# The input projection of a hybrid layer: plain 32-bit matmuls in place of three products of rounded halves, and a ring of three weight chunks

## The chip, the cores and the metric

The kernel runs on one core of one Trainium2 chip. The metric is the time of one execution in microseconds, as the median of the timed runs. The profiler recorded one execution of the kernel before.

## The reference

The program is one hybrid layer for 1024 prompt tokens and 64 sample tokens (8 sequences of 8), all in 32-bit floats, with model width 1024:

```python
xn = rmsnorm(x, norm_mix)
z = xn @ w_in                      # (1088, 1024) @ (1024, 6416)
gq, gk, gv, gg, glr, sq, sk, sv, gate_a, gate_b = split(z)
log_a = log_sigmoid(glr @ gla_w_decay + gla_b_decay) / 16
o_a = gated linear attention(gq, gk, gv, log_a) ... * silu(gg)
o_b = windowed attention with sinks(sq, sk, sv)
h = x + (sigmoid(gate_a) * (o_a @ w_branch_a) + sigmoid(gate_b) * (o_b @ w_branch_b)) @ w_out
h = h + peer_ffn(rmsnorm(h, norm_ffn))   # 8 heads choose 16 of 16384 experts each, rows gathered
y = rmsnorm(h, norm_final)
```

The change lies in `z = xn @ w_in` alone (and in the small product `glr @ gla_w_decay` by the split of its columns).

## The kernel before

Three stages run one after the other, each in a block of its own, with a barrier between: `project_stage` (norm, `z`, the decay sums), `mix_stage` (both attentions and the branch products) and `peer_stage` (the output product and the experts). Results pass from one to the next through DRAM (`z_tok`, `z_feat`, `z_kv`, `z_kT`, `z_b`, `merged`).

`project_stage` works with the 1088 tokens as 9 tiles (the last has 64 tokens and is padded to 128) and with the weights as 13 chunks: one small chunk of 272 columns (rank 16, 128 keys, 128 values), 8 token chunks of 512 columns (values and gates, results with tokens on the partitions) and 4 feature chunks of 512 columns (queries and keys, results with features on the partitions).

Each operand of a product is split: ScalarE writes a rounded copy of type float32r (`xh` at L216 for x, `wh` at L223 for a weight chunk), VectorE subtracts it from the original (`xl` at L317, `wl` at L309), and TensorE adds three products into one bank, high by high, high by low and low by high (L373 to L375). The helper `product` does so for 8 k-steps, so 24 matmuls make one result of up to 128 x 512. Three PSUM banks and three staging buffers (`SLOTS`) take turns; ScalarE copies each result out, with its activation, in `take` (L229) and issues its store.

The order on TensorE: for each tile, transposes of the normed tile (L396), and then the keys-and-values product of the tile before (256 columns). Next, with `GROUPS` of 512, 512 and 64 tokens, three products for the transposed keys and three for the rank-16 rows. Then 8 token chunks of 9 products; ahead of each of the first four stand three small decay matmuls (L419, 16 partitions deep), whose results VectorE and ScalarE turn into `z_b`. Last, 4 feature chunks, each with 4 blocks of 128 features, and in each block one product for each group. Behind each chunk TensorE waits for its own last matmul and counts up `chunk_used`.

SP loads: the constants, then the x tiles into three buffers (tile t waits for normed tile t - 3), with the small chunk behind tile 0. There is one raw buffer for weight chunks, `w`; SP loads chunk c + 1 into it when the low half of chunk c is made, while the halves have two buffers each.

Of the kernel before, what the change touches and what calls it, by code (L numbers as in the profile page):

```python
# [20 lines left out]
F32 = mybir.dt.float32  # L21
# [6 lines left out]
P = 128  # L28
# [64 lines left out]
GROUPS = [(0, BANK), (BANK, BANK), (2 * BANK, NSAMP)]  # L93
# [5 lines left out]
def project_stage(nc, sem, x_dram, g_mix_dram, w_big_dram, w_small_dram, w_decay_dram, b_decay_dram,  # L99
                  z_tok, z_feat, z_kv, z_kT, z_b):  # L100

    SLOTS = 3
    TOK_CHUNKS, FEAT_CHUNKS = 8, 4  # L110
    NT = TILES + 1
# [3 lines left out]
    with ExitStack() as ctx:  # L115
# [36 lines left out]
        xh_ready = sem("j_xh_ready")  # L152
        xl_ready = sem("j_xl_ready")
        w_in = sem("j_w_in")
        wh_ready = sem("j_wh_ready")
        wl_ready = sem("j_wl_ready")
# [11 lines left out]
        tick = sem("tick")  # L168
# [5 lines left out]
        @block.sync  # L174
        def _(sp):
            sp.dma_start(g_mix[:, :], g_mix_dram.to_broadcast([P, D])).then_inc(consts, 16)
            sp.dma_start(w_decay[:, :], w_decay_dram).then_inc(consts, 16)
            sp.dma_start(b_decay[:, :], b_decay_dram).then_inc(consts, 16)
            for t in range(NT):
                wait(sp, xn_ready, t - 2)  # L180
                sp.dma_start(x[0:n_of(t), t % 3, :], x_dram[t * P:t * P + n_of(t), :]).then_inc(x_in[t % 3], 16)
                if t == 0:
                    sp.dma_start(w[:, 0:KT * SMALL], w_small_dram.rearrange("p k n -> p (k n)")).then_inc(w_in, 16)
            sp.wait_ge(wl_ready, 1)
            sp.dma_start(w[:, :], w_big_dram[0]).then_inc(w_in, 16)
            with sp.Fori(1, TOK_CHUNKS + FEAT_CHUNKS) as c:
                wait_alone(sp, wl_ready, c + 1, tick)
                sp.dma_start(w[:, :], w_big_dram[bass.ds(c, 1), :, :].rearrange("o p n -> p (o n)")).then_inc(w_in, 16)

        @block.gpsimd  # L190
        def _(pool):
# [9 lines left out]
            for half in (xh, xl):  # L201
                pool.memset(half[:, :, TOK:PAD].bitcast(F32), 0.0).then_inc(made, 1)
# [6 lines left out]
        def _(act):  # L209
            act.wait_ge(made, 5)  # L210

            def transposed(t):
                n = n_of(t)
                for i in range(2):
                    act.wait_ge(xnT_ps, 2 * t + i + 1)
                    act.activation(xh[:, 4 * i:4 * i + 4, t * P:t * P + n], t_ps[i][:, :, 0:n],  # L216
                                   ACT.Copy).then_inc(xh_ready, 1)

            def high(c, s, width=KT * CHUNK):

                act.wait_ge(w_in, 16 * (c + 1))
                wait(act, chunk_used, c - 1)
                act.activation(wh[:, s, 0:width], w[:, 0:width], ACT.Copy).then_inc(wh_ready, 1)  # L223
# [13 lines left out]
            for t in range(NT):  # L237
# [10 lines left out]
                if t == 1:  # L248
                    high(0, 0, KT * SMALL)
# [6 lines left out]
            def tokens(c, func):  # L256
                for t in range(NT):
                    take(NS + c * NT + t, t % SLOTS, USES + c * (NT // SLOTS) + t // SLOTS, n_of(t), CHUNK, func,
                         z_tok[t * P:t * P + n_of(t), bass.ds(c * CHUNK, CHUNK)])
# [11 lines left out]
            high(1, 1)  # L271
# [7 lines left out]

            high(2, 0)  # L280
            for c in range(GLA_HEADS):
                decay(c)
                tokens(c, ACT.Copy if c < 2 else ACT.Silu)
                high(c + 3, (c + 1) % 2)
            with act.Fori(2, TOK_CHUNKS // 2) as i:
                for s in range(2):
                    tokens(2 * i + s, ACT.Sigmoid)
                    high(2 * i + s + 3, (s + 1) % 2)
            base, uses = NS + TOK_CHUNKS * NT, USES + TOK_CHUNKS * NT // SLOTS
            for c in range(FEAT_CHUNKS):  # L290
                for b in range(CHUNK // P):
                    for g, (g0, gn) in enumerate(GROUPS):
                        take(base + c * NF + b * 3 + g, g, uses + c * 4 + b, P, gn, ACT.Copy,
                             z_feat[bass.ds(c * 4 + b, 1), :, g0:g0 + gn].rearrange("o p n -> p (o n)"))
                if c + 2 < FEAT_CHUNKS:
                    high(TOK_CHUNKS + c + 3, (c + 1) % 2)
# [5 lines left out]
        def _(dve):  # L302
            chain = Chain(dve, vstep)
            dve.wait_ge(consts, 48)

            def split(c, s, width=KT * CHUNK):

                dve.wait_ge(wh_ready, c + 1)
                dve.tensor_tensor(wl[:, s, 0:width], w[:, 0:width], wh[:, s, 0:width].bitcast(F32), ALU.subtract  # L309
                                  ).then_inc(wl_ready, 1)  # L310

            def low_half(t):
                n = n_of(t)
                for i in range(2):
                    dve.wait_ge(xh_ready, 2 * t + i + 1)
                    cols = slice(t * P, t * P + n)
                    dve.tensor_tensor(xl[:, 4 * i:4 * i + 4, cols], t_ps[i][:, :, 0:n],  # L317
                                      xh[:, 4 * i:4 * i + 4, cols].bitcast(F32), ALU.subtract).then_inc(xl_ready, 1)

            for t in range(NT):  # L320
# [8 lines left out]
                if t:  # L329
                    low_half(t - 1)  # L330
                if t == 1:
                    split(0, 0, KT * SMALL)
            low_half(NT - 1)
# [19 lines left out]
            split(1, 1)  # L353
            for j in range(GLA_HEADS):
                shift(j)
                split(j + 2, j % 2)
                decay(j)
            with dve.Fori(3, (TOK_CHUNKS + FEAT_CHUNKS) // 2) as i:
                for s in range(2):
                    split(2 * i + s, s)  # L360
            split(TOK_CHUNKS + FEAT_CHUNKS, 0)

        @block.tensor
        def _(pe):
            pe.wait_ge(made, 5)
            pe.wait_ge(consts, 48)
            def product(item, slot, width, lhs, rhs):

                wait(pe, staged, item - SLOTS + 1)
                out = m_ps[slot][:, 0:width]  # L370
# [7 lines left out]
            def xn_part(start, width):  # L378
                return lambda k: [half[:, k, start:start + width] for half in (xh, xl)]

            def w_part(s, start, width, columns=CHUNK):
                return lambda k: [half[:, s, k * columns + start:k * columns + start + width] for half in (wh, wl)]

            def keys_values(t):
                pe.wait_ge(wl_ready, 1)
                pe.wait_ge(xl_ready, 2 * (t + 1))
                product(t, t % SLOTS, 2 * KV, xn_part(t * P, P), w_part(0, RANK, 2 * KV, SMALL))

            for t in range(NT):
                n = n_of(t)  # L390
                pe.wait_ge(xn_ready, t + 1)
                for i in range(2):
                    wait(pe, xl_ready, 2 * (t - 1) + i + 1)
# [8 lines left out]
            def tokens(c, s):  # L402
                pe.wait_ge(wl_ready, c + 2)
                for t in range(NT):
                    product(NS + c * NT + t, t % SLOTS, CHUNK, xn_part(t * P, P), w_part(s, 0, CHUNK))
                pe.wait_ge(m_done, NS + (c + 1) * NT)
                pe.sem_inc(chunk_used, 1)

            for g, (g0, gn) in enumerate(GROUPS):
                product(NT + g, g, gn, w_part(0, RANK, KV, SMALL), xn_part(g0, gn))  # L410
            for g, (g0, gn) in enumerate(GROUPS):
                product(NT + 3 + g, g, gn, w_part(0, 0, P, SMALL), xn_part(g0, gn))
            pe.wait_ge(m_done, NS)
            pe.sem_inc(chunk_used, 1)
            pe.wait_ge(staged, NS)
            for j in range(GLA_HEADS):
                for g, (g0, gn) in enumerate(GROUPS):
                    wait(pe, z_taken, 3 * (j - 1) + g + 1)
                    pe.matmul(z_ps[g][:, 0:gn], w_decay[:, j * DK:(j + 1) * DK], low[:, g0:g0 + gn],  # L419
                              start=True, stop=True).then_inc(z_done, 1)  # L420
                tokens(j, (j + 1) % 2)
            with pe.Fori(GLA_HEADS // 2, TOK_CHUNKS // 2) as i:
                for s in range(2):
                    tokens(2 * i + s, (s + 1) % 2)
            base = NS + TOK_CHUNKS * NT
            with pe.Fori(0, FEAT_CHUNKS // 2) as i:
                for s in range(2):
                    c = 2 * i + s
                    pe.wait_ge(wl_ready, TOK_CHUNKS + c + 2)
                    for b in range(CHUNK // P):  # L430
                        for g, (g0, gn) in enumerate(GROUPS):
                            product(base + c * NF + b * 3 + g, g, gn, w_part((s + 1) % 2, b * P, P), xn_part(g0, gn))
                    pe.wait_ge(m_done, base + (c + 1) * NF)
                    pe.sem_inc(chunk_used, 1)
# [1481 lines left out]
```

## Time and profile before

| | |
|---|---|
| median of three timed runs | 4674.58 us (4658.86 to 4685.12) |
| span of the profiled execution, first to last instruction | 4664.4 us |
| time of the profiled execution beside its span | not given; its span lies within the timed runs |
| TensorE, VectorE, ScalarE, GpSimd busy, of the span | 83%, 53%, 23%, 53% |
| the projection | from 0 to 714.6 us |

The share of an engine is a mean over stages that differ. In rows with the heading "busy (x)", each engine has its busy time in the stretch and, in brackets, its number of records. PEclk is the granted clock of TensorE as a share of 2.4 GHz. A matmul's record is longer than the time that it keeps the array from the next one: records of a train overlap, and the distance between two starts is what one costs.

### The profile page before, as it was taken

What the parts mean: (1) busy time and instruction counts of PE and PEld (TensorE: products, weight loads), DVE (VectorE), ACT (ScalarE), POOL (GpSimd) and SP (SyncE); (2) the same over time, 40 slices, a digit from 0 to 9 for tenths busy, and PEclk for the clock granted to TensorE, in tenths of its full rate; (3) what the DMA queues carried; (4) which work ended last, traced back from release to release, by engine and by line L of the source; (5) the groups of instructions that cost most, each with busy time, mean ns of one, the idle gap of its engine ahead of it and who ended that gap; (6) DMA issues with size and microseconds to landing.
All of it is one profiled execution on the core that took longest, in us unless ns stands there. A gap on an engine that the chain in (4) does not pass through costs nothing.

```text
span 4664.4 us, 46976 instructions
## 1 busy us (share of the span) xinstructions
PE 3850.8 (83%) x13480; PEld 2174.6 (47%) x13480; DVE 2478.5 (53%) x6136; ACT 1078.6 (23%) x2482; POOL 2471.3 (53%) x2212
## 2 busy tenths in 40 slices
PE   8999997899884878787887787787788787878787
PEld 7888885555442334343343343343334343434332
DVE  3111004655434666666666666666666666666665
ACT  4221113333210212212222212222222121212221
POOL 0000000000002777777777777777777777777766
PEclk9999997999967999898999898989898999898989
DMA  3222214221136999999999999999999999999988
GB/s 135 89 85 99 77 41 155 75 65 46 53 100 252 369 379 350 385 368 362 368 375 371 367 382 363 360 373 361 358 389 352 363 374 364 346 374 358 361 322 309
DMA packets 393667, 1291.38 MB, mean 277 GB/s; under 512 B 48440, under 2 KB 84536, under 8 KB 391368
## 3 DMA queue, kind: packets, MB, share of 16 engines
q0 software_dynamic: 313920, 1143.22, 65.1%
q1 hardware_dynamic: 61080, 116.93, 7.4%
q10 hardware_dynamic: 18432, 28.42, 1.7%
q8 instruction: 109, 1.79, 0.2%
q14 instruction: 126, 1.03, 0.1%
HBM read 1243.87 MB, written 45.71 MB: 276 GB/s over the span
## 4 chain that ended last, share of the span: by engine, by line
PE 30%; DVE 14%; DMA 12%; issue 8%; POOL 3%; ACT 2%; POOLq 0%; ACTq 0%; DVEq 0%; SPq 0%
PE e_o_ps L1776 24%; DMA e_u_rows<-in_u,e_expert 8%; PE e_q_ps L1744 4%; DMA e_v_rows<-in_v,e_expert 3%; POOL e_v_rows L1429 2%; POOL e_u_rows L1429 1%; DVE e_pairs L1583 1%; DVE e_pairs L1608 1%; DVE e_top_idx L1585 1%; DVE e_top_idx L1582 1%; DVE e_pairs L1612 1%; DVE e_picked L1614 1%; DVE e_top_val L1584 1%; DVE e_pos L1585 1%; PE e_w_ps L1731 1%
## 5 line engine op out<-in xcount | busy, mean ns | idle before, releaser
L1776 PE MATMUL e_o_ps<-e_v_rows,e_diag 128*128 128x512 f32 (+1 forms) x4352 | 2061.4, 626 | 380.7 <-ACT e_diag L1499 289.3
L1631 DVE CUSTOM_DVE_ANT_0 e_u_rows<-e_u_rows,e_xn 128x1024 f32<-128x1024 f32 x1088 | 1300.6, 1223 | 1058.0 <-DMA e_u_rows<-in_u,e_expert 974.5
L1776 PEld LDWEIGHTS e_o_ps<-e_v_rows,e_diag 128*128 128x128 f32 (+1 forms) x4352 | 828.9, 197 | 1464.2 <-issue 1375.3
L1429 POOL DMA_INDIRECT e_v_rows<-in_v,e_expert x1024 | 1177.2, 1150 | 351.1 <-issue 250.8
L1429 POOL DMA_INDIRECT e_u_rows<-in_u,e_expert x1024 | 1114.3, 1088 | 376.4 <-issue 268.7
L1499 ACT ACTIVATE e_diag<-e_ident,e_weight 128x128 f32<-128x128 f32 x1024 | 361.9, 395 | 872.9 <-PE e_o_ps L1776 869.4
L1744 PEld LDWEIGHTS e_q_ps<-e_xnT,e_wq 128*128 128x128 f32 x2304 | 307.7, 209 | 117.9 <-issue 109.2
L1744 PE MATMUL e_q_ps<-e_xnT,e_wq 128*128 128x128 f32 x2304 | 314.4, 294 | 40.3 <-issue 34.0
L578 POOL TENSOR_TENSOR p_gate<-p_gate,gn 128x1024 f32<-128x1024 f32 x8 | 18.9, 2357 | 448.9 <-DMA p_gate<-z_tok 448.9
L373 PE MATMUL j_m<-j_wh,j_xh 128*128 128x512 f32 (+1 forms) x648 | 248.0, 383 | 4.5 <-DVE j_wl L309 2.5
L374 PE MATMUL j_m<-j_wl,j_xh 128*128 128x512 f32 (+1 forms) x648 | 246.2, 380 | 0.0
L375 PE MATMUL j_m<-j_wh,j_xl 128*128 128x512 f32 (+1 forms) x648 | 245.9, 380 | 0.0
L730 POOL MEMSET m_ident<- 128x128 f32 x1 | 0.2, 204 | 457.1 <-POOLq L115 457.1
L309 DVE TENSOR_TENSOR j_wl<-j_w,j_wh 128x4096 fp32r<-128x4096 f32 (+1 forms) x13 | 55.5, 4271 | 339.1 <-ACT j_wh L223 339.1
L1491 ACT ACTIVATE e_gelus<-e_dots 128x16 f32<-128x16 f32 (+1 forms) x72 | 15.5, 215 | 952.2 <-DVE e_dots L1631 952.2
L229 ACT ACTIVATE j_stage<-j_m 128x512 f32<-128x512 f32 (+1 forms) x132 | 70.5, 534 | 506.9 <-PE j_m L375 506.8
L1484 ACT ACTIVATE e_e_top<-e_best,e_neg_best 128x16 f32<-128x16 f32 x72 | 22.1, 307 | 599.7 <-DVE e_expert L1615 599.7
L373 PE MATMUL j_m<-j_xh,j_wh 128*128 128x512 f32 (+1 forms) x432 | 152.3, 353 | 2.2 <-ACT j_stage L229 2.2
L374 PE MATMUL j_m<-j_xl,j_wh 128*128 128x512 f32 (+1 forms) x432 | 152.2, 352 | 0.0
L375 PE MATMUL j_m<-j_xh,j_wl 128*128 128x512 f32 (+1 forms) x432 | 151.7, 352 | 0.0
L1731 PE MATMUL e_w_ps<-e_wo,e_room 128*128 128x512 f32 x288 | 130.1, 601 | 16.0 <-DMA e_room<-merged 16.0
L373 PEld LDWEIGHTS j_m<-j_wh,j_xh 128*128 128x128 f32 x648 | 123.2, 190 | 29.4 <-DVE j_wl L309 2.9
(255 smaller groups left out, 3930.1 us busy)
## 6 DMA issues: line engine op xcount, KB each, us to landing
j_w<-in_w_big SPq DMA_DIRECT2D x12, 2048.0 KB, 8.1
z_tok<-j_stage ACTq DMA_DIRECT2D x64, 256.0 KB, 2.0
e_u_rows<-in_u,e_expert POOLq DMA_INDIRECT x1024, 6.3
e_v_rows<-in_v,e_expert POOLq DMA_INDIRECT x1024, 6.3
z_feat<-j_stage ACTq DMA_DIRECT2D x32, 256.0 KB, 2.0
e_wq<-in_wq SPq DMA_DIRECT2D x2, 4096.0 KB, 24.0
e_room<-merged SPq DMA_DIRECT2D x9, 512.0 KB, 6.6
e_h_next<-in_x SPq DMA_DIRECT2D x9, 512.0 KB, 9.3
```

The lines of the kernel that those rows point to most:

```text
L229: act.activation(stage[0:n, slot, 0:width], m_ps[slot][0:n, 0:width], func).then_inc(staged, 1)
L309: dve.tensor_tensor(wl[:, s, 0:width], w[:, 0:width], wh[:, s, 0:width].bitcast(F32), ALU.subtract).then_inc(wl_ready, 1)
L373: pe.matmul(out, lh, rh, start=(k == 0), stop=False)
L374: pe.matmul(out, lh, rl, start=False, stop=False)
L375: last = pe.matmul(out, ll, rh, start=False, stop=(k == KT - 1))
L1429: pool.indirect_dma_start(ring[:, k % size, :], None, table, bass.IndirectOffsetOnAxis(ap=index[:, h % IDX, k:k + 1], axis=0)).then_inc(go ...
L1499: act.activation(diag[:, k % DIAGS, 0:eye.shape[1]], eye[:, :], ACT.Copy, scale=weight[:, h % 2, k:k + 1]).then_inc(diag_ready, 1)
L1585: chain.step(dve.max_index(indices[:, 8:16], values[:, 8:16], rest))
L1631: dve.tensor_tensor_reduce(u_rows[:, k % U_RING, :], u_rows[:, k % U_RING, :], xn[:, :], 1.0, 0.0, ALU.mult, ALU.add, dots[:, h % 2, k:k + ...
L1731: last = pe.matmul(w_ps[:, c * BANK:(c + 1) * BANK], mT[:, k, :], wo[:, k, c * BANK:(c + 1) * BANK], start=(k == 0), stop=(k == KT - 1))
L1744: last = pe.matmul(q_ps[:, half, :], wq[:, k, j * P:(j + 1) * P], xnT[:, k, :], start=(k == 0), stop=(k == KT - 1))
L1776: last = pe.matmul(o_ps[0:n, c * BANK:(c + 1) * BANK], diag[:, k % DIAGS, 0:n], v_rows[:, k % V_RING, c * BANK:(c + 1) * BANK], start=Fals ...
```

## The change

The halves go. x is kept as `xT`, a plain 32-bit transposed copy that ScalarE writes out of PSUM, and `product` issues one plain 32-bit matmul for each k-step. The weight chunks land in a ring of three buffers, each with its own semaphore, and TensorE reads them there; chunk c is loaded when TensorE has left chunk c - 3. SP issues chunk 0 behind x tile 0, chunk 1 behind x tile 2, the others behind all x tiles. The groups of tokens are 363, 363 and 362 instead of 512, 512 and 64. The loops over chunks are written out.

```diff
-GROUPS = [(0, BANK), (BANK, BANK), (2 * BANK, NSAMP)]
+THIRD = 363
+GROUPS = [(0, THIRD), (THIRD, THIRD), (2 * THIRD, TOK - 2 * THIRD)]
...
-        xh = sb("j_xh", [P, KT, PAD], F32R)
-        xl = sb("j_xl", [P, KT, PAD], F32R)
-        w = sb("j_w", [P, KT * CHUNK])
-        wh = sb("j_wh", [P, 2, KT * CHUNK], F32R)
-        wl = sb("j_wl", [P, 2, KT * CHUNK], F32R)
+        xT = sb("j_xT", [P, KT, PAD])
+        w = sb("j_w", [P, W_RING, KT * CHUNK])
...
+            def chunk(c):
+
+                wait(sp, chunk_used, c - W_RING + 1)
+                if c == 0:
+                    sp.dma_start(w[:, 0, 0:KT * SMALL], w_small_dram.rearrange("p k n -> p (k n)")).then_inc(w_in[0], 16)
+                else:
+                    sp.dma_start(w[:, c % W_RING, :], w_big_dram[c - 1]).then_inc(w_in[c % W_RING], 16)
...
                 if t == 0:
-                    sp.dma_start(w[:, 0:KT * SMALL], w_small_dram.rearrange("p k n -> p (k n)")).then_inc(w_in, 16)
-            sp.wait_ge(wl_ready, 1)
-            sp.dma_start(w[:, :], w_big_dram[0]).then_inc(w_in, 16)
-            with sp.Fori(1, TOK_CHUNKS + FEAT_CHUNKS) as c:
-                wait_alone(sp, wl_ready, c + 1, tick)
-                sp.dma_start(w[:, :], w_big_dram[bass.ds(c, 1), :, :].rearrange("o p n -> p (o n)")).then_inc(w_in, 16)
+                    chunk(0)
+                if t == 2:
+                    chunk(1)
+            for c in range(2, CHUNKS):
+                chunk(c)
...
-                    act.activation(xh[:, 4 * i:4 * i + 4, t * P:t * P + n], t_ps[i][:, :, 0:n],
-                                   ACT.Copy).then_inc(xh_ready, 1)
-
-            def high(c, s, width=KT * CHUNK):
-
-                act.wait_ge(w_in, 16 * (c + 1))
-                wait(act, chunk_used, c - 1)
-                act.activation(wh[:, s, 0:width], w[:, 0:width], ACT.Copy).then_inc(wh_ready, 1)
+                    act.activation(xT[:, 4 * i:4 * i + 4, t * P:t * P + n], t_ps[i][:, :, 0:n],
+                                   ACT.Copy).then_inc(xT_ready, 1)
...
                 for k in range(KT):
-                    (lh, ll), (rh, rl) = lhs(k), rhs(k)
-                    pe.matmul(out, lh, rh, start=(k == 0), stop=False)
-                    pe.matmul(out, lh, rl, start=False, stop=False)
-                    last = pe.matmul(out, ll, rh, start=False, stop=(k == KT - 1))
+                    last = pe.matmul(m_ps[slot][:, 0:width], lhs(k), rhs(k), start=(k == 0), stop=(k == KT - 1))
...
+            def arrived(c):
+
+                pe.wait_ge(w_in[c % W_RING], 16 * (c // W_RING + 1))
+
+            def release(items):
+
+                pe.wait_ge(m_done, items)
+                pe.sem_inc(chunk_used, 1)
```

## Rows read from the trace of the kernel before

**Rows 1.** The page, busy time, share of the span and instructions of each engine.

```profile
PE 3850.8 (83%) x13480; PEld 2174.6 (47%) x13480; DVE 2478.5 (53%) x6136; ACT 1078.6 (23%) x2482; POOL 2471.3 (53%) x2212
```

**Rows 2.** Stretches: length, busy time by engine (records), clock, DMA share, GB/s.

```profile
core 0: us, PE busy (x) PEld busy (x) DVE busy (x) ACT busy (x) POOL busy (x), PEclk, DMA share, GB/s
0.00:57.00 57.00, 38.38 (x290) 36.43 (x291) 27.18 (x46) 28.44 (x57) 2.70 (x11) 1.00 0.47 163
57.00:84.30 27.30, 27.28 (x144) 23.01 (x142) 4.42 (x1) 6.41 (x7) 0.00 (x0) 1.00 0.28 100
84.30:88.60 4.30, 4.02 (x6) 1.83 (x6) 0.96 (x2) 3.77 (x2) 0.00 (x0) 0.50 0.00 0
88.60:494.20 405.60, 403.07 (x1747) 328.88 (x1746) 58.91 (x31) 96.13 (x103) 2.34 (x4) 0.99 0.25 91
494.20:714.60 220.40, 218.14 (x1152) 187.34 (x1152) 13.28 (x3) 33.97 (x52) 0.00 (x0) 1.00 0.17 60
714.60:1430.00 715.40, 604.95 (x2804) 355.05 (x2804) 346.87 (x1037) 221.28 (x647) 25.13 (x21) 0.87 0.26 82
1430.00:4664.00 3234.00, 2554.97 (x7340) 1242.02 (x7340) 2026.85 (x5017) 688.58 (x1617) 2441.09 (x2176) 0.90 0.96 362
```

**Rows 3.** Timeline of TensorE in the projection: start us, us, what.

```profile
53.06 0.28 PE L373 MATMUL j_m<-j_wh,j_xh 128*128 128x256 f32 x1
...
56.26 0.28 PE L373 MATMUL j_m<-j_wh,j_xh 128*128 128x256 f32 x1
...
236.67 0.39 PE L373 MATMUL j_m<-j_wh,j_xh 128*128 128x512 f32 x1
...
242.79 0.39 PE L373 MATMUL j_m<-j_wh,j_xh 128*128 128x512 f32 x1
...
698.20 0.19 PE L373 MATMUL j_m<-j_xh,j_wh 128*128 128x64 f32 x1
...
711.78 0.19 PE L373 MATMUL j_m<-j_xh,j_wh 128*128 128x64 f32 x1
```

**Rows 4.** Line 565, its matmuls with `wa`: records, shape, busy us, mean ns.

```profile
L565 PE MATMUL R<-wa,p_oaT 128*128 128x512 f32 x256 | 116.8, 611 | 1.0 <-DVE p_oaT L525 1.0
```

**Rows 5.** Timeline of TensorE in the later stages, plain 32-bit matmuls.

```profile
885.56 0.59 PE L905 MATMUL O<-v,scm 128*128 128x256 f32 x2
886.00 0.59 PE L906 MATMUL O<-S,qb 128*128 128x256 f32 x2
...
889.09 7.03 PE L565 MATMUL R<-wb,p_obT 128*128 128x512 f32 x16
895.96 0.59 PE L905 MATMUL O<-v,scm 128*128 128x256 f32 x2
...
2508.00 13.90 PE L1776 MATMUL e_o_ps<-e_v_rows,e_diag 128*128 128x512 f32 x32
2521.74 1.95 PE L1744 MATMUL e_q_ps<-e_xnT,e_wq 128*128 128x128 f32 x16
```

**Rows 6.** Timeline of the first tiles, ScalarE and TensorE.

```profile
13.49 0.60 ACT L216 ACTIVATE j_xh<-j_t 128x512 fp32r<-128x512 f32 x1 [0.97 <-PE j_t L396]
14.95 1.94 PE L396 MATMUL j_t<-j_ident,j_room 128*128 128x128 f32 x8 [0.65 <-DVE j_xl L317]
19.36 0.58 PE L373 MATMUL j_m<-j_wh,j_xh 128*128 128x256 f32 x1 [2.46 <-DVE j_wl L309]
```

**Rows 7.** Waits of TensorE, 0 to 57 us: us in total, times, longest.

```profile
PE j_t L396 <- DVE j_xl L317: 3.8, 4, 1.1
```

**Rows 8.** The page, DMA issues: KB each, us from issue to landing.

```profile
j_w<-in_w_big SPq DMA_DIRECT2D x12, 2048.0 KB, 8.1
```

**Rows 9.** Timeline of the decay matmuls, and two stretches behind the first group.

```profile
84.58 4.10 PE L419 MATMUL j_z<-j_room,j_w_decay 16*128 16x512 f32 x6 [0.30 <-ACT j_room L277]
...
192.29 2.12 PE L419 MATMUL j_z<-j_room,j_w_decay 16*128 16x512 f32 x6
...
92.00:94.00 2.00, 2.00 (x6) 1.52 (x6) 1.67 (x1) 1.98 (x2) 0.00 (x0) 0.50 0.03 8
94.00:96.00 2.00, 2.00 (x9) 1.65 (x8) 0.64 (x1) 1.32 (x2) 0.00 (x0) 0.86 0.64 131
```

More of the change, by code:

```diff
@@ L151, in project_stage @@
         xnT_ps = sem("j_xnT_ps")
[L152 to L156, printed above, removed]
+        xT_ready = sem("j_xT_ready")
+        w_in = [sem(f"j_w_in{i}") for i in range(W_RING)]
         chunk_used = sem("j_chunk_used")
@@ L200, in _ @@
             pool.memset(keep[:, SEQ:TOK:STEPS], 0.0).then_inc(made, 1)
-            for half in (xh, xl):
-                pool.memset(half[:, :, TOK:PAD].bitcast(F32), 0.0).then_inc(made, 1)
+            pool.memset(xT[:, :, TOK:PAD], 0.0).then_inc(made, 1)
             for j in range(GLA_HEADS):
@@ L277, in _ @@
                 act.activation(low[:, g0:g0 + gn], m_ps[g][0:RANK, 0:gn], ACT.Copy).then_inc(staged, 1)
[L280 to L288, printed above, removed]
-            base, uses = NS + TOK_CHUNKS * NT, USES + TOK_CHUNKS * NT // SLOTS
[L290 to L296, printed above, removed]
+            for c in range(TOK_CHUNKS):
+                if c < GLA_HEADS:
+                    decay(c)
+                tokens(c, ACT.Copy if c < 2 else ACT.Silu if c < 4 else ACT.Sigmoid)
+            base, uses = NS + TOK_CHUNKS * NT, USES + TOK_CHUNKS * NT // SLOTS
+            for b in range(FEAT_CHUNKS * CHUNK // P):
+                for g, (g0, gn) in enumerate(GROUPS):
+                    take(base + b * 3 + g, g, uses + b, P, gn, ACT.Copy, z_feat[b, :, g0:g0 + gn])
             uses += FEAT_CHUNKS * NF // SLOTS
@@ L351, in decay @@
                 dve.tensor_scalar(la[:, 1, :], la[:, 1, :], 1.0 / 16.0, None, ALU.mult).then_inc(b_ready, 1)
-            split(1, 1)
             for j in range(GLA_HEADS):
                 shift(j)
-                split(j + 2, j % 2)
                 decay(j)
[L358 to L361, printed above, removed]
         @block.tensor
         def _(pe):
-            pe.wait_ge(made, 5)
+            pe.wait_ge(made, 4)
             pe.wait_ge(consts, 48)
@@ L369, in product, with x_part, w_part @@
                 wait(pe, staged, item - SLOTS + 1)
-                out = m_ps[slot][:, 0:width]
                 for k in range(KT):
-                    (lh, ll), (rh, rl) = lhs(k), rhs(k)
-                    pe.matmul(out, lh, rh, start=(k == 0), stop=False)
-                    pe.matmul(out, lh, rl, start=False, stop=False)
-                    last = pe.matmul(out, ll, rh, start=False, stop=(k == KT - 1))
+                    last = pe.matmul(m_ps[slot][:, 0:width], lhs(k), rhs(k), start=(k == 0), stop=(k == KT - 1))
                 last.then_inc(m_done, 1)
[L378 to L382, printed above, removed]
+            def x_part(start, width):
+                return lambda k: xT[:, k, start:start + width]
+            def w_part(c, start, width, columns=CHUNK):
+                return lambda k: w[:, c % W_RING, k * columns + start:k * columns + start + width]
+            def arrived(c):
[3 more added lines that the diff above has]
+                pe.sem_inc(chunk_used, 1)
             def keys_values(t):
-                pe.wait_ge(wl_ready, 1)
-                pe.wait_ge(xl_ready, 2 * (t + 1))
-                product(t, t % SLOTS, 2 * KV, xn_part(t * P, P), w_part(0, RANK, 2 * KV, SMALL))
+                if t == 0:
+                    arrived(0)
+                pe.wait_ge(xT_ready, 2 * (t + 1))
+                product(t, t % SLOTS, 2 * KV, x_part(t * P, P), w_part(0, RANK, 2 * KV, SMALL))
             for t in range(NT):
@@ L415, in _ @@
+            release(NS)
             pe.wait_ge(staged, NS)
[L416 to L424, printed above, removed]
@@ L425, in _ @@
-            base = NS + TOK_CHUNKS * NT
[L426 to L434, printed above, removed]
+            for c in range(TOK_CHUNKS):
+                if c < GLA_HEADS:
+                    for g, (g0, gn) in enumerate(GROUPS):
+                        wait(pe, z_taken, 3 * (c - 1) + g + 1)
+                        pe.matmul(z_ps[g][:, 0:gn], w_decay[:, c * DK:(c + 1) * DK], low[:, g0:g0 + gn],
+                                  start=True, stop=True).then_inc(z_done, 1)
+                tokens(c)
@@ L437 @@
+            base = NS + TOK_CHUNKS * NT
+            for c in range(FEAT_CHUNKS):
+                arrived(TOK_CHUNKS + c + 1)
+                for b in range(CHUNK // P):
+                    for g, (g0, gn) in enumerate(GROUPS):
+                        product(base + c * NF + b * 3 + g, g, gn, w_part(TOK_CHUNKS + c + 1, b * P, P), x_part(g0, gn))
+                release(base + (c + 1) * NF)
 class Tail:
```

43 lines of the change are left out of this document (11 added, 32 removed).

## The prediction

> **What bounds the kernel now.** I read the shares of the whole span first: TensorE is busy for 3850.8 us of 4664.4 [rows 1]. That is a mean over three stages, so the stretches come next [rows 2]. The projection ends at 714.6 us, and in it TensorE is the wall: 27.28 us busy of 27.30, 403.07 of 405.60, 218.14 of 220.40. VectorE has 58.91 and ScalarE 96.13 us of work in the 405.6 us stretch, and the DMA share there is 0.25. In the last stretch (1430 to 4664 us) the DMA share is 0.96: that stage has another limit, and the change does not touch it. Only the first 57 us are not TensorE's alone (38.38 us busy): there the norm of a tile, its transposes and its copies run in a chain.
>
> So the one question is what a product costs TensorE before and after. Duration columns do not tell it, since records overlap; distances between starts do.
>
> **Before.** Columns of 512: the record at 236.67 and the one at 242.79 us are nine k-steps of three matmuls apart, 6.12/27 = 0.2267 us a matmul, 0.680 us a k-step. Columns of 256 (keys and values): 53.06 to 56.26 us, also 27 matmuls, 0.1185 us each, 0.356 us a k-step. One 128-row block of a feature chunk (a 64-wide product, then the next block's two 512-wide ones): 698.20 to 711.78 us, 13.58 us [rows 3].
>
> **After.** The same kernel multiplies plain 32-bit tiles in its later stages. In the code, line 565 issues 8 tiles x 2 halves x 8 k = 128 matmuls with `wa`, and the trace has 256 records of 128x512 [rows 4]: a plain matmul leaves two records. Sixteen of them, one group of eight matmuls, run from 889.09 to 895.96 us: 6.87/16 = 0.4294 us a record, 0.859 us a matmul. A longer train with other operands says the same: 32 records from 2508.00 to 2521.74 us, 0.4294 each. At 256 columns two records take 886.00 - 885.56 = 0.44 us [rows 5]. So the time goes with the columns, 0.859 us for 512, of which 2 x 512 columns x 2 at 2.4 GHz are 0.853 us: four column times and 3 ns a record. For 363 columns that makes 2 x (0.3025 + 0.003) = 0.611 us, an estimate between the rows of 256 and 512.
>
> One plain matmul (0.859 us) thus replaces three that took 0.680 us together. Three matmuls become one, and the one is dearer than the three by 0.179 us.
>
> **The parts, in order of time.**
>
> *Keys and values, 19.36 to 56.6 us.* 72 k-steps of 256 columns: 0.356 us before; after, 0.44 at most by the row, 0.432 by the column rule. +0.076 x 72 = +5.5 us. Against it stand two gains. The first product starts at 19.36 us because it waits for the low half of the small weights (2.46 us of idle), and the second tile's transposes at 14.95 because of the low half of x; after, they need only ScalarE's copy, which begins at 13.49 and takes 0.60 us. So the transposes start near 14.2, end near 16.0 at the rate they had, and the first product starts at about 16.1: -3.3 us [rows 6]. TensorE waited 3.8 us in four places for the low half [rows 7]; the first, 0.65, is counted, and the other 3.2 us lie behind a product that is now longer, while the copy is one engine earlier: -3.2 us. Sum -1.0 us. Bounds: -4 (all of it and a shorter chain) and +5.5 (ScalarE's chain holds TensorE as long as before).
>
> In this stretch SP issues the 2 MB of chunk 1 behind x tile 2 and ahead of tile 3, on the queue that tiles 3 to 8 use. Such a load lands in 8.1 us [rows 8]. It goes out at once, while tile 3 is asked for only when the first tile is normed, just ahead of the transposes, and is wanted two tiles later, each some 4 us of TensorE ((56.6 - 19.4)/9). That covers it; if it did not, tile 3 would be up to 8 us late. Chunk 2 stands behind all x loads, and later chunks wait for a chunk that TensorE has left: a chunk lasts over 50 us, its load 8. The ring is never late, and it takes away nothing either: TensorE is already busy to 99%.
>
> *Transposed keys and the rank-16 rows, 57.0 to 84.3 us.* Two blocks, 27.3 us before. After: 2 x 3 groups x 8 k x 0.611 = 29.3 us. +2.0.
>
> *Decay products and the clock.* The first group of decay matmuls takes 4.10 us, the later ones 2.12: TensorE's granted clock fell to 0.50 (1.2 GHz) at 84.3 us, just behind a 2.6 us train of 64-wide products and a short wait, and is still 0.50 at 92 to 94 and 0.86 at 94 to 96 us, back at 2.4 GHz near 94.6 [rows 2, 9]. The later decay groups follow 512-wide work and the clock stays up. After the change no product is 64 wide, so I take the later groups as the nearest rows and expect no fall: -2.0 us for the decay group and half of the 6.0 us from 88.6, in the weights' work -2.8: -4.8 us. Bounds -4.8 and 0.3 (it falls all the same). The new equal thirds leave the decay columns at 1088: nothing else changes there.
>
> *Token chunks, 88.6 to 494.2 us.* 8 chunks x 9 tiles x 8 k = 576 k-steps: 576 x (0.859 - 0.680) = +103 us. Nothing hides it, since TensorE idles 2.5 us in 405.6. ScalarE's copy of a result and its store have 6.9 us per product instead of 5.4.
>
> *Feature chunks, 494.2 to 714.6 us.* 16 blocks: before 13.58 us, after 24 x 0.611 = 14.66. +1.08 x 16 = +17.3 us. Here equal thirds save what 64-wide products cost beyond their columns; so this part loses only 8% where tokens lose 26%. The last product is 363 wide instead of 64, which adds some 0.3 us of copy and store before the next stage may start.
>
> *Taken off, at nothing:* ScalarE's rounding of each chunk and VectorE's subtraction, one memset, the loops. All lie beside TensorE. Instructions fetched without loops are no more per microsecond than in the first four token chunks, which are unrolled before too.
>
> **Sum.** -1.0 + 2.0 - 4.8 + 103 + 17.3 + 0.3 = +116.8 us; I take +116. The projection ends near 830 us, and everything after it moves as a block: the next stage's first loads are issued only when this one's last store has landed.
>
> The profiled span is 4664.4 us; no other time of that execution is given. It lies within the three timed runs (4658.86 to 4685.12) and 10 below their median, 4674.58. The same difference on the median gives 4790 us, +2.5%.
>
> **A rule that speaks against this.** The rows say 0.859 us for 512 plain columns, four column times. The Trainium skill (Perfetto Trace Analysis, Engine Utilization) halves the array's output rate for "FP32_LOW_HIGH", which read for a whole matmul is two column times. It would turn the loss into a gain; the trace disagrees wherever a group of eight is timed. It is the fourth rival below.
>
> **Rivals.**
>
> 1. *The clock falls before the decay products all the same, and the first tiles keep their waits.* For it: it fell there, and the idle before the decay group stays. Against it: the 64-wide train is gone. Time: 4790 + 5.1 + 6.5 = 4802, and with a late tile 3 at most 4810. Chance 0.2; within my range.
>
> 2. *Long plain trains do not hold 2.4 GHz.* The clock is 0.87 in the stretch of 714.6 to 1430 us, which is all plain matmuls, and 0.90 behind it; the longest dense train I timed is 14 us, while here it would be 700. Against it: those stretches also have TensorE idle (604.95 busy of 715.4), and in the timed trains the rate is that of 2.4 GHz. At a mean of 0.95, 740 us of products take 5% more: +39, so 4829. Chance 0.04.
>
> 3. *363 columns cost what 512 do*, because groups start at an odd column and no row has such a width. 768 records of features and 96 of the two small blocks x (0.4294 - 0.3055) = +107, so 4897. Nothing in the trace speaks for it; the time of the plain rows goes with the columns. Chance 0.03.
>
> 4. *The other side: a plain matmul needs two column times.* Then each record pair is one pass shown twice, at 0.429 us for 512. Place: every product from 57 us on. Token -144.6 (576 x (0.429 - 0.680)), features 16 x (7.33 - 13.58) = -100, the small blocks -13, the clock's -5: 4412 us. It decides for faster as soon as a plain k-step of 512 costs under 0.680 us. Against it stand both timed trains, whose count of matmuls comes from the code. Chance 0.02.
>
> **Numbers.** Forecast 0.70 (4790, with run-to-run spread and the bounds of the first stretch), rival 1 0.20, rival 2 0.04, rival 3 0.03, rival 4 0.02, and 0.01 for an offset elsewhere that leaves the kernel within 0.5%. The range, 4772 to 4810, takes the forecast with the spread of the timed runs (about 13 to either side), the lower bound of the first tiles and the whole of rival 1; rivals 2 to 4 stay out. About 0.5% (23 us) is what a measurement can tell from no change. Faster 0.02, same 0.01, slower 0.97.
>
> **What would show it.** Plain projection matmuls of 512 at 0.429 us between records, two records each, and 363-wide ones at 0.305. The token stretch near 506 us, the features near 238, with TensorE busy to 99% and clock 1.00. No half clock before the first decay group. The first product near 16 us. The stages behind the projection as long as before (about 3950 us). The forecast is wrong if the matmul rate in the projection differs from that in the later stages, or if those stages change their length by more than 15 us.

## The result and the profile after

The changed kernel takes 4789.67 us in the median (4784.80 to 4790.70, four runs) against 4679.85 us (4658.86 to 4686.85, four runs): ratio 1.024, interval 1.021 to 1.027. The forecast was 4790 with 4772 to 4810. The profiled run took 4784.8 us, its span 4783.0, so 1.8 us lie around a span; the profiled spans differ by 118.6 us. That the median hit the forecast to a third of a microsecond is luck: runs of the kernel before differ among themselves by 28 us. Its median rose from 4674.58 us over three runs to 4679.85 over four, so the medians lie 109.8 us apart, against 116 in the forecast. What can be judged is the profile, stretch by stretch.

Stretches of the changed kernel, in the columns of [rows 2]:

```profile
core 0: us, PE busy (x) PEld busy (x) DVE busy (x) ACT busy (x) POOL busy (x), PEclk, DMA share, GB/s
0.00:54.40 54.40, 41.44 (x216) 36.47 (x217) 14.31 (x27) 26.27 (x55) 2.24 (x10) 1.00 0.59 210
54.40:84.40 30.00, 29.46 (x97) 17.98 (x96) 0.00 (x0) 3.19 (x7) 0.00 (x0) 1.00 0.06 21
84.40:86.60 2.20, 2.19 (x6) 1.03 (x7) 1.19 (x2) 0.00 (x0) 0.00 (x0) 0.91 0.83 216
86.60:592.20 505.60, 503.89 (x1171) 221.96 (x1170) 23.72 (x22) 69.82 (x95) 2.35 (x4) 1.00 0.19 72
592.20:828.90 236.70, 235.11 (x768) 145.05 (x768) 0.00 (x0) 23.21 (x49) 0.00 (x0) 1.00 0.15 56
828.90:1544.60 715.70, 605.29 (x2804) 353.47 (x2804) 349.12 (x1037) 221.52 (x647) 25.18 (x21) 0.87 0.27 83
1544.60:4783.00 3238.40, 2549.58 (x7340) 1244.70 (x7340) 2027.91 (x5017) 688.71 (x1617) 2436.34 (x2176) 0.90 0.96 361
```

Against [rows 2], the token stretch grew from 405.6 to 505.6 us and the feature stretch from 220.4 to 236.7. The next stage is the same (715.4 and 715.7). VectorE and ScalarE lost 35 and 26 us of work in the token stretch, but TensorE had waited for ScalarE there and in the feature chunks for 3.0 us only, and no more than these 3.0 us could come back.

The timeline of TensorE in the changed kernel, to be read beside [rows 3, 5, 6, 9]:

```profile
12.96 3.80 PE L355 MATMUL j_t<-j_ident,j_room 128*128 128x128 f32 x16 [12.96 <-DVE j_room L290]
16.56 4.31 PE L324 MATMUL j_m<-j_w,j_xT 128*128 128x256 f32 x16
...
43.22 3.62 PE L324 MATMUL j_m<-j_w,j_xT 128*128 128x256 f32 x16
...
54.43 5.96 PE L324 MATMUL j_m<-j_xT,j_w 128*128 128x363 f32 x19
...
84.41 2.26 PE L377 MATMUL j_z<-j_room,j_w_decay 16*128 16x363 f32 x6 [0.55 <-ACT j_room L264]
86.60 63.55 PE L324 MATMUL j_m<-j_w,j_xT 128*128 128x512 f32 x144
...
343.10 62.04 PE L324 MATMUL j_m<-j_w,j_xT 128*128 128x512 f32 x144 [0.30 <-PE j_m L324]
...
592.46 58.78 PE L324 MATMUL j_m<-j_xT,j_w 128*128 128x363 f32 x192 [0.30 <-PE j_m L324]
```

A token chunk is 72 matmuls, 144 records, in 62.04 us. Less the 0.59 us of the last record that is 143 distances of 0.430 us: the rate of the later stages [rows 5], held for a whole chunk. A feature chunk is 192 records in 58.78 us, 0.305 us a record of 363 columns (the last lasts 0.47 and is left out of the distances). The idle time in brackets behind each chunk, 0.30 us, is TensorE's wait for its own last matmul.

The first thing that the next stage does is a common end mark of the projection. Before and after:

```profile
716.80 0.20 POOL L730 MEMSET m_ident<- 128x128 f32 x1 [457.07 <-POOLq L115]
```

```profile
831.37 0.20 POOL L682 MEMSET m_ident<- 128x128 f32 x1 [538.58 <-POOLq L111]
```

+114.6 us. Behind the mark the spans have 3947.6 and 3951.6 us left; those 4 us lie within what this part varies by, since over the profiles of this case, whose code behind the mark is the same, it took from 3932.9 us (halves with even groups) to 3968.5 (four products).

### The profile page after: what moved, and what is told of

Read it like the earlier page. It is cut to its first block, busy times and chain, and to the rows that moved or that the text cites. A ratio compares the mean times of both kernels' runs of the same rounds, so it can differ in the third digit from the quotient of the medians.

```text
span 4783.0 us, 44460 instructions
## 1 busy us (share of the span) xinstructions
PE 3967.0 (83%) x12400; PEld 2020.7 (42%) x12400; DVE 2416.3 (51%) x6105; ACT 1032.7 (22%) x2468; POOL 2466.1 (52%) x2211
## 4 chain that ended last, share of the span: by engine, by line
PE 29%; DVE 15%; DMA 10%; issue 8%; POOL 3%; ACT 2%; POOLq 0%; ACTq 0%; DVEq 0%; SPq 0%
PE e_o_ps L1728 23%; DMA e_u_rows<-in_u,e_expert 8%; PE e_q_ps L1696 3%; DMA e_v_rows<-in_v,e_expert 2%; POOL e_v_rows L1381 2%; POOL e_u_rows L1381 2%; DVE e_pairs L1535 1%; DVE e_pairs L1560 1%; DVE e_top_idx L1537 1%; DVE e_top_idx L1534 1%; DVE e_pairs L1564 1%; DVE e_picked L1566 1%; DVE e_top_val L1536 1%; PE e_w_ps L1683 1%; DVE e_pos L1537 1%
## 5 line engine op out<-in xcount | busy, mean ns | idle before, releaser
L324 PE MATMUL j_m<-j_w,j_xT 128*128 128x512 f32 (+1 forms) x1296 | 531.1, 571 | 1.2 <-PE j_m L324 1.2
L324 PEld LDWEIGHTS j_m<-j_w,j_xT 128*128 128x128 f32 x1296 | 246.2, 191 | 282.7 <-issue 279.1
L749 DVE TENSOR_SCALAR rel<-b 128x128 f32<-128x128 f32 x256 | 52.9, 279 | 592.0 <-DMA v<-z_tok 592.0
L324 PE MATMUL j_m<-j_xT,j_w 128*128 128x363 f32 (+1 forms) x864 | 264.5, 468 | 1.2 <-PE j_m L324 1.2
L219 ACT ACTIVATE j_stage<-j_m 128x512 f32<-128x512 f32 (+2 forms) x132 | 70.6, 535 | 668.6 <-PE j_m L324 668.6
L324 PEld LDWEIGHTS j_m<-j_xT,j_w 128*128 128x128 f32 x864 | 163.2, 189 | 102.5 <-issue 3.7
L517 PE MATMUL R<-wa,p_oaT 128*128 128x512 f32 x256 | 119.7, 623 | 1.0 <-DVE p_oaT L477 1.0
L517 PE MATMUL R<-wb,p_obT 128*128 128x512 f32 x256 | 112.3, 592 | 0.0
```

Of the source, the lines that this page charges most:

```text
L219: act.activation(stage[0:n, slot, 0:width], m_ps[slot][0:n, 0:width], func).then_inc(staged, 1)
L324: last = pe.matmul(m_ps[slot][:, 0:width], lhs(k), rhs(k), start=(k == 0), stop=(k == KT - 1))
L517: last = pe.matmul(R[0:n, c, :], lhsT[:, k, 0:n], w[:, k, c * BANK:(c + 1) * BANK], start=(k == 0), stop=(k == KT - 1))
L749: chain.step(dve.tensor_scalar(rel[:, h % 2, j, :], b[:, h, :], ref, -CLAMP, ALU.subtract, ALU.max))
```

## Experiments

Each is an edit of the kernel before or of the changed one. Behind "against" stands the kernel before, run beside it. Where there is only one timed execution, the end mark of the projection is compared, as the part behind it varies by 36 us: that one execution took 4862.61 us with four products, 4787.01 with a ring of two, 4897.13 with a ring of one, 4786.56 with a product ahead of the decay group, and 4863.75 and 4868.60 with the 16-deep and the 128-deep added groups. In a part that is left alone, the marks differ by 1 to 2 us: the first transposes start between 11.95 and 13.03 us, and a fall of the clock, told below, adds 1.7.

**Halves with even groups.** Kernel before with one edit (364, 364 and 360 columns, where the changed kernel has 363, 363 and 362):

```diff
-GROUPS = [(0, BANK), (BANK, BANK), (2 * BANK, NSAMP)]
+GROUPS = [(0, 364), (364, 364), (728, TOK - 728)]
```

> The kernel before with its three products of halves, and only the groups changed, to 364, 364 and 360 tokens. Theory (a product costs its column times plus some 13 ns a matmul, and the narrow 64-wide one costs 0.112 us instead of 0.040): one block of a feature chunk takes 24 x 3 x 0.164 = 11.8 us instead of 13.58, over 18 blocks -32 us; the chip's clock no longer falls ahead of the decay products or falls for a shorter time, -2 to -5 us. Profiled span near 4630, ratio to before 0.992 to 0.993. Rival (a block costs what its 1088 columns cost, however they are cut): no change, ratio 1.000.

Measured: 4631.71 us against 4668.47, ratio 0.992 (0.991 to 0.994). End mark:

```profile
685.08 0.20 POOL L730 MEMSET m_ident<- 128x128 f32 x1 [432.18 <-POOLq L115]
```

-31.7 us against 716.80. In the feature chunks three matmuls of 364 columns start 0.50 us apart (650.12 the first of a k-step, 656.12 that of twelve k-steps later), 0.167 us each. A block takes 12.0 us instead of 13.58, a little over the 11.8 expected, which makes 29 us over 18 blocks where 32 were expected. The other 3 us are the clock's, within the 2 to 5 expected. It fell once, behind the first decay group and not ahead of it:

```profile
84.00:86.00 2.00, 2.00 (x7) 1.58 (x6) 1.41 (x1) 1.98 (x3) 0.00 (x0) 0.53 0.03 8
86.00:88.00 2.00, 2.00 (x7) 1.59 (x6) 2.00 (x1) 1.97 (x2) 0.00 (x0) 0.61 0.00 0
```

So the groups alone, with what they did to the clock, are worth 32 us to the halves; a narrow product costs far more than its columns. The change joined two edits of opposite sign. Against halves with even groups, the plain matmuls cost 146 us (831.37 - 685.08), not 115.

**Plain matmuls with the old groups.** Changed kernel with the `GROUPS` of before.

> The changed kernel with the old groups of 512, 512 and 64. Theory (a plain record costs two column times but never under 0.106 us): a 64-wide matmul takes 0.21 us, a block 8 x (2 x 0.859 + 0.21) = 15.5 us instead of 14.64, over 18 blocks +15 us on the changed kernel: about 4805. On the clock: if a narrow train ahead of the decay products makes it fall, it falls near 85 us as in the kernel before and stays low for some 10 us (+3 to +5 us more); if it was the idle time and the 16-row decay matmuls, it falls late and for 3.4 us as in the changed kernel. Rival (cost by columns alone): 4790.

Measured: 4801.09 us against 4668.47, ratio 1.028 (1.027 to 1.030). End mark:

```profile
847.07 0.20 POOL L682 MEMSET m_ident<- 128x128 f32 x1 [551.75 <-POOLq L111]
```

+15.7 us on the changed kernel, as worked out. A block takes 15.57 us; less 16 matmuls of 0.859 that leaves 0.11 us for each of the 16 records that are 64 wide, the price of a 64-wide matmul of halves too (0.112). Of the two ways the clock could go, the second came: up to 88 us it stayed high behind the 64-wide products, and then it was low for 3.4 us.

```profile
86.00:88.00 2.00, 2.00 (x7) 0.99 (x6) 1.68 (x3) 0.18 (x1) 0.00 (x0) 1.00 0.68 279
88.00:90.00 2.00, 2.00 (x4) 0.73 (x3) 0.00 (x0) 1.98 (x2) 0.00 (x0) 0.52 1.01 434
```

The two edits are now apart on both sides: the plain products cost 130 us with the old groups (847.07 - 716.80) and 146 with the even ones; even groups give 32 us to the halves (3 of them by the clock) and 16 to plain products.

**A fourth product of halves.** Even groups, and low by low added:

```diff
-                    last = pe.matmul(out, ll, rh, start=False, stop=(k == KT - 1))
+                    pe.matmul(out, ll, rh, start=False, stop=False)
+                    last = pe.matmul(out, ll, rl, start=False, stop=(k == KT - 1))
```

> The kernel before with groups of 364, 364 and 360 and a fourth product of halves, low by low, which the kernel before leaves out. Theory (a plain 32-bit matmul costs what four passes over its columns cost, and rounded halves cost the same passes plus some 13 ns for each matmul): a k-step of 512 columns takes 4 x 0.2267 = 0.907 us against the plain 0.859, a feature block 24 x 4 x 0.1663 = 16.0 us against 14.64; the projection ends 25 (token chunks) + 24 (blocks) + 3 to 7 us (first tiles) after that of the changed kernel, 885 to 890 us. Rival (a wall other than TensorE's passes sets the plain kernel's time): four products end far from the plain kernel, over 900 or under 850 us.

```profile
891.68 0.20 POOL L731 MEMSET m_ident<- 128x128 f32 x1 [577.52 <-POOLq L115]
```

+60.3 us on the changed kernel; the mark lies 2 us above the upper end of what was expected. The token chunks took 28 us more than in the changed kernel (25 expected), the 18 blocks 24 (24), the first tiles 8 (3 to 7), and TensorE's pauses ahead of chunks 2; the clock did not fall at all, which gave 2 back. In the token chunks a matmul still costs 0.227 us:

```profile
320.27 0.39 PE L373 MATMUL j_m<-j_wh,j_xh 128*128 128x512 f32 x1
320.50 0.39 PE L374 MATMUL j_m<-j_wl,j_xh 128*128 128x512 f32 x1
320.73 0.39 PE L375 MATMUL j_m<-j_wh,j_xl 128*128 128x512 f32 x1
320.95 0.39 PE L376 MATMUL j_m<-j_wl,j_xl 128*128 128x512 f32 x1
321.18 0.39 PE L373 MATMUL j_m<-j_wh,j_xh 128*128 128x512 f32 x1
```

Four of them are 0.91 us, a plain one 0.86: it costs what four passes over 512 columns cost (4 x 213 ns at 2.4 GHz) with less on top. That fits four internal passes; the runs show the price, not what the array does in them.

**Only the high halves.** Kernel before, one product in place of three:

```diff
-                    pe.matmul(out, lh, rh, start=(k == 0), stop=False)
-                    pe.matmul(out, lh, rl, start=False, stop=False)
-                    last = pe.matmul(out, ll, rh, start=False, stop=(k == KT - 1))
+                    last = pe.matmul(out, lh, rh, start=(k == 0), stop=(k == KT - 1))
```

> The kernel before with only the product of the two rounded high halves; the two products with a low half are left out, while both low halves are still made. Theory (TensorE is the wall by a wide margin, and the rest waits for it): a token chunk asks 72 x 0.227 = 16.3 us of TensorE, and the load of the single raw buffer, ScalarE's rounding and VectorE's subtraction in a row ask 8.1 + 3.6 + 4.4 = 16.1 and some 1.5 us of waits, so a chunk takes 17 to 19 us instead of 50.7, a feature chunk 18 to 20 instead of 55, and the projection ends near 300 us. Rival (the splitting already holds TensorE somewhere): a token chunk of 25 us or more.

Measured: 4297.17 us (one run; the kernel before 4657.60 beside it).

```profile
344.55 0.20 POOL L728 MEMSET m_ident<- 128x128 f32 x1 [186.06 <-POOLq L115]
```

The direction was right and the size was not: 345 instead of 300. ScalarE's roundings show the pitch of the chunks: 25 to 27 us for the token chunks with decay sums, the rival's figure, and 21 to 24 for the later ones, instead of 17 to 20. What ended last for ScalarE from 60 to 345 us, and for TensorE (us, times, longest):

```profile
ACT j_stage L229 <- PE j_m L373: 51.4, 54, 2.3
ACT j_stage L229 <- DMA z_tok<-j_stage: 50.6, 15, 7.1
ACT j_stage L229 <- ACT j_stage L229: 21.3, 38, 0.8
...
PE j_m L373 <- ACT j_stage L229: 43.5, 17, 9.7
```

I had costed only the load and the two halves. TensorE now waits 43.5 us for ScalarE, whose round has nine results to copy out, nine stores to issue, the next high half to make, and waits for staging buffers whose store is under way. That this round is the next wall is argued and not shown: ScalarE waited as long for TensorE's results, and TensorE's own clock was down too (0.89 from 74 to 210 us). For this case the run shows how much room lay beside TensorE: with a third of its matmuls left, the projection was 372 us shorter.

**A ring of two, and of one.** Changed kernel with `W_RING = 2`; and with `W_RING = 1`, each chunk loaded when TensorE has left the one before, chunk 1 behind the x tiles.

> The changed kernel with two weight buffers instead of three. Theory (TensorE is the wall and a load of 8 us lies beside a chunk of over 58 us): the projection ends at 831 us as with three, within 0.5 us. Rival (the ring gives part of the time back, by earlier loads): some microseconds later for each of the 12 chunks.

> The changed kernel with one weight buffer, chunk 1 loaded behind the small products instead of behind x tile 2. Theory (a ring of two hides every load, of one none): TensorE idles some 8.5 us ahead of each of the 12 chunks, and its clock falls in each pause and stays low for some microseconds of work, 2 to 3 us more: 12 x 11 = 130 us, projection near 962 us. Rival (no clock penalty): 12 x 8.5 = 102 us, near 933.

End marks, two and one:

```profile
829.60 0.20 POOL L682 MEMSET m_ident<- 128x128 f32 x1 [538.59 <-POOLq L111]
```

```profile
934.39 0.20 POOL L680 MEMSET m_ident<- 128x128 f32 x1 [620.23 <-POOLq L111]
```

Two buffers end 1.8 us before three, more than the 0.5 us allowed for. All of it lies in the first tiles, where the ring is not yet at work: the transposed keys start at 52.62 us and not at 54.43, as its first transposes began at 11.95 us and not at 12.96, and its first product ran at full clock, 3.62 us and not 4.31. From there on the two are alike. The third buffer is worth nothing. One buffer costs 103 us against three. TensorE's waits in that kernel (us, times, longest):

```profile
PE j_m L322 <- DMA j_w<-in_w_big: 87.1, 12, 8.1
```

7.3 us of idle for each of 12 chunks; the rest is the clock, low for the first 3 us of work behind a pause (5 us behind the first), so that a token chunk takes 63.7 us instead of 62.0, and a feature chunk 60.3 instead of 58.8. It was so behind all 12 pauses. So 12 x (7.3 - 0.3 + 1.65) = 104. The total is the one that I gave to the rival, whose reason (no clock penalty) is wrong: pause and penalty were each put too high by me.

**The clock behind the decay products.** Four edits. First, a token product ahead of the first decay group:

```diff
...
+            tokens(0, 0, 1)
             pe.wait_ge(staged, NS)
...
```

> The changed kernel with the first product of the first token chunk put ahead of the first decay group, so that TensorE has work while ScalarE copies the rank-16 rows. Theory (the idle 0.55 us and what surrounds it made the clock fall): no half clock near 86 us, the projection ends 2 us earlier, at 829 us. Rival (the 16-row decay matmuls themselves make it fall): the clock falls behind the first decay group as before, and only the 0.55 us is won.

The first group was followed by no fall, but two of the other three were; the end mark came at 833.54 us, 2.2 later than in the changed kernel, 1.7 of them by the second fall. The expectation failed. A fall shows as a chunk of 63.7 us instead of 62.0:

```profile
148.94 2.07 PE L380 MATMUL j_z<-j_room,j_w_decay 16*128 16x363 f32 x6
150.94 63.77 PE L324 MATMUL j_m<-j_w,j_xT 128*128 128x512 f32 x144
214.85 2.06 PE L380 MATMUL j_z<-j_room,j_w_decay 16*128 16x363 f32 x6
216.84 62.07 PE L324 MATMUL j_m<-j_w,j_xT 128*128 128x512 f32 x144
```

Then 36 added groups of three matmuls of 384 columns, ahead of each product of token chunks 4 to 7, once 16 partitions deep (as here) and once 128 deep:

```diff
                 for t in range(NT):
+                    for g in range(3 if c >= GLA_HEADS else 0):
+                        pe.matmul(t_ps[g % 2][:, 0:3, :].rearrange("p a b -> p (a b)"), w_decay[:, 0:P], low[:, 0:3 * P],
+                                  start=True, stop=True)
```

> The changed kernel with three more matmuls, 16 partitions deep and 384 columns wide, of the kind of the decay group, ahead of each of the 36 products of token chunks 4 to 7; their results are written to a free bank and not used. They take 36 x 3 x 0.65 = 70 us by themselves. Theory (the shallow decay matmuls make the clock fall now and then, for 3.4 us, as behind one or two of the four decay groups of the runs so far): several falls in this part, each 1.7 us, between 10 and 20 of them, 17 to 34 us on top of the 70. Rival (the falls have nothing to do with the depth): none or one, as in the dense part so far, 70 us.

> The same with added matmuls that are 128 partitions deep, with as many columns. Theory (depth matters): no fall in this part, 36 x 3 x 0.645 = 70 us and nothing on top. Rival (any break in the stream of accumulating products does it): as many falls as with 16 partitions.

The 16-deep groups brought 3 falls, not 10 to 20, and each at the first group of a chunk, behind the pause at the chunk's end, 0.15 us of idle (the products at 344.50, 429.11 and 596.64 us take 8.83 instead of 7.13). The 32 groups inside chunks brought none, and the 128-deep groups none at all. The first four of these lines are of the 16-deep kernel, the last three of the 128-deep one:

```profile
342.40 2.17 PE L365 MATMUL j_t<-j_room,j_w_decay 16*128 16x384 f32 x6
344.50 8.83 PE L324 MATMUL j_m<-j_w,j_xT 128*128 128x512 f32 x16
353.26 2.20 PE L365 MATMUL j_t<-j_room,j_w_decay 16*128 16x384 f32 x6
355.39 7.13 PE L324 MATMUL j_m<-j_w,j_xT 128*128 128x512 f32 x16
...
341.68 2.17 PE L365 MATMUL j_t<-j_xT 128*128 128x384 f32 x6 [0.15 <-PE j_m L324]
343.69 7.03 PE L324 MATMUL j_m<-j_w,j_xT 128*128 128x512 f32 x16
...
352.50 7.03 PE L324 MATMUL j_m<-j_w,j_xT 128*128 128x512 f32 x16
```

The price of the groups was off too: by the end marks (918.25 and 899.16 us), 87 us in all for the 16-deep ones, 5 of them for the falls, and 68 for the 128-deep, against 70. Depth has a price beside the falls: inside a chunk two products start 9.19 us apart with a 16-deep group between them (355.39 and 364.58) and 8.81 with a 128-deep one (343.69 and 352.50), so the shallow group takes 0.4 us more for the same columns. Why is open.

Last, no pauses behind chunks, on the halves with even groups:

```diff
...
-                wait(act, chunk_used, c - 1)
+                wait(act, m_done, 0 if isinstance(c, int) and c < 2 else
+                     NS + (c - 2) * NT if not isinstance(c, int) or c <= TOK_CHUNKS + 2 else
+                     NS + TOK_CHUNKS * NT + (c - 2 - TOK_CHUNKS) * NF)
...
-                pe.wait_ge(m_done, NS + (c + 1) * NT)
-                pe.sem_inc(chunk_used, 1)
...
```

> The kernel before with groups of 364, 364 and 360, and without TensorE's wait for its own last matmul behind each chunk: ScalarE waits for the count of results instead. Theory (each wait stops the stream for some 0.3 us, and only shallow decay matmuls behind such a pause make the clock fall): TensorE has 12 to 13 pauses less, 3 to 5 us, no fall of the clock behind the second to fourth decay group, the first may still fall since it waits for ScalarE's copy. The projection ends near 681 us against 685 with the pauses; ratio to before 0.991 to 0.992. Rival (the pauses lie beside the drain of the pipeline and cost nothing): 685.

```profile
676.81 0.20 POOL L726 MEMSET m_ident<- 128x128 f32 x1 [425.47 <-POOLq L115]
```

8.3 us earlier than with pauses (685.08), twice what I had put: 4.4 us of waits that the profile names, 1.6 us of a fall that did not come, and some 2 us that are left for the 11 restarts behind a pause together (the first record of a chunk is longer than the rest). Even the first decay group, whose wait for ScalarE remained (0.55 us), was followed by no fall. The timed runs cannot tell the two apart: 4622.85 us against 4660.38, ratio 0.992 (0.989 to 0.995). Both are about 0.8% faster than the kernel before, and so faster than the changed one too.

## Why the prediction was right

Step by step, from the starts and ends of TensorE's trains; the mark is the end mark.

| step | forecast | measured | from |
|---|---|---|---|
| first tiles | -1.0 | -2.2 | 56.61 and 54.43 us |
| transposed keys, rank-16 rows | +2.0 | +1.8 | 27.67 and 29.43 us |
| first decay group with its wait, and token chunks | +98.2 | +98.0 | 410.6 and 508.6 us |
| feature chunks | +17.3 | +16.4 | 219.67 and 236.03 us |
| last copy and store | +0.3 | +0.6 | 2.2 and 2.9 us |
| sum | +116.8 | +114.6 | the marks |

*The main step held:* three rounded products take 0.680 us, one plain matmul 0.859, nothing lies beside it, 576 times. Its rate came from trains of 7 and 14 us in other stages, and it held for trains of 62. From its first start to its last end a token chunk takes 49.25 us before (at full clock) and 62.04 after: 102.3 us over eight, of the 103 forecast. That the whole row came out at 98.0 instead of 98.2 is in part luck: the clock gave back 3.1 us and not 4.8, and TensorE's pauses ahead of chunks, which the forecast left as they were, shrank by 1.3 us in this row. TensorE's waits ahead of all eight chunks without a decay group, kernel before (us, times, longest):

```profile
PE j_m L373 <- ACT j_stage L229: 3.0, 5, 0.8
PE j_m L373 <- PE j_m L375: 1.2, 3, 0.5
```

In the changed kernel these eight pauses are 0.30 us each.

*The estimate for 363 columns held:* 0.305 us a record, without a row of that width before.

*First tiles.* The first product starts at 16.56 us, not 16.1, as the first transposes began 0.6 us later; after that TensorE did not wait once, and nine products and seven sets of transposes run back to back. The step came out 1.2 us better than its middle value, and the larger part of that is a term that the sum did not have: the clock was still at 1.2 GHz when the first product began. In the kernel before, matmuls of 256 columns stand 0.21 us apart until 22.7 us, and then 0.12:

```profile
22.30 0.41 PE L374 MATMUL j_m<-j_wl,j_xh 128*128 128x256 f32 x1
22.51 0.41 PE L375 MATMUL j_m<-j_wh,j_xl 128*128 128x256 f32 x1
...
23.05 0.28 PE L375 MATMUL j_m<-j_wh,j_xl 128*128 128x256 f32 x1
23.16 0.28 PE L373 MATMUL j_m<-j_wh,j_xh 128*128 128x256 f32 x1
```

So its first product ran at half clock for over 3 us and lost some 1.7 us by it; the changed kernel's lost 0.7 (4.31 us instead of 3.62). The PEclk column says 1.00 in this stretch for both, and the distances say otherwise. The other terms of the step were each within 1 us of what they were put at.

*The clock step failed in part.* I said no fall, for want of a 64-wide train. It fell all the same, behind the first decay group, as these stretches of the changed kernel show:

```profile
86.00:88.00 2.00, 2.00 (x4) 0.84 (x3) 1.12 (x2) 0.67 (x1) 0.00 (x0) 0.55 0.90 385
88.00:90.00 2.00, 2.00 (x4) 0.77 (x3) 0.00 (x0) 1.97 (x3) 0.00 (x0) 0.59 1.03 442
90.00:92.00 2.00, 2.00 (x6) 0.86 (x5) 0.00 (x0) 1.98 (x2) 0.00 (x0) 1.00 0.21 82
```

It cost 1.7 us here and 4.8 before [rows 9], so most of the gain came. Whether it came for the reason that I gave is open. For it: the halves with even groups, which have no 64-wide train, show the same late fall of 3.4 us. Against it: plain 64-wide products stood ahead of the first decay group without a longer fall. Why the clock fell ahead of that group in the kernel before, and stayed low for 10 us, is not shown: it is one event in one profile.

*The rivals.* Of the first, the clock fell, but for 3.4 us, and the waits of the first tiles went. Long plain trains keep 2.4 GHz (clock 1.00 over 505.6 us). 363 columns do not cost what 512 do. A plain matmul is not two column times: 0.859 us for 512 columns is four of them. The Trainium skill (Perfetto Trace Analysis, Engine Utilization) divides the array's output rate by two for FP32_LOW_HIGH. Read for one record, 0.430 us, the trace agrees; read for a whole matmul, which is two records, it does not.

*What the forecast did not do* is price its two edits apart. It said that equal thirds save what 64-wide products cost beyond their columns, and put no number to it. Even groups alone would have made the kernel before faster; the rows for it, 13.58 us a block of which the narrow product takes 2.7 for 64 of 1088 tokens, were in front of me.

## What to carry to other kernels

Price a matmul by the distance between starts in a train, and count records against the code before trusting a mean: here one plain 32-bit matmul was two records and 0.859 us, three products of rounded halves 0.680. Where TensorE is busy to 99%, as here, work taken from other engines brought 3 us at most and a third buffer nothing; its own matmuls count, and a remainder of 64 columns beside two of 512 cost 29 us over 18 blocks of halves where three even parts do the same work. A change that carries two edits should be priced edit by edit, as the better kernel may be the one with half of it.

## What the runs showed of the hardware that I had not expected

Behind a pause of 0.15 to 0.55 us and then a few matmuls that are 16 partitions deep, the clock sometimes fell for 3.4 us, at a cost of 1.7 us. Leaving out the long fall of the kernel before, and the kernels with a ring of one and with high halves only, whose pauses are long:

| | followed by a fall |
|---|---|
| decay groups behind such a pause: changed kernel, and with old groups, a ring of two, a product ahead, 16-deep and 128-deep groups added | 1 of 4, 2 of 4, 1 of 4, 2 of 3, 1 of 4, 1 of 4 |
| the same with halves: even groups, four products, no pauses behind chunks | 1 of 4, 0 of 4, 0 of 1 |
| added 16-deep groups behind a pause | 3 of 4 |
| added 128-deep groups behind a pause | 0 of 4 |
| added 16-deep groups without a pause | 0 of 32 |
| decay groups without a pause (a product ahead; no pauses behind chunks) | 0 of 1, 0 of 3 |
| pauses of 0.30 us with no shallow group, changed kernel | 0 of 8 |

Short pause and shallow matmuls together raise the chance; they do not settle it, and where it falls changes from run to run. That depth matters rests on 3 of 4 against 0 of 4, which is little. With pauses of some 8 us (ring of one) no shallow matmul was needed: the clock was low behind each of the 12.

Small pauses cost more than their named idle time: 4.4 us of waits removed gave 8.3 us, 1.6 of them by the clock.
